# Sampled attention: page blocks turned on VectorE, scores on 32x32 tiles of TensorE

### What is the reference?

```python
def page_step(carry, pages):
    m, l, acc = carry
    c = cache_kv_latent[pages].astype(f32)
    kr = cache_k_rope[pages].astype(f32)
    s = (jnp.einsum('bshc,bpc->bshp', q_lat, c) + jnp.einsum('bshr,bpr->bshp', qr, kr)) * MLA_SCALE
    m_new = jnp.maximum(m, s.max(-1))
    corr = jnp.exp(m - m_new)
    p = jnp.exp(s - m_new[..., None])
    return (m_new, l * corr + p.sum(-1), acc * corr[..., None] + jnp.einsum('bshp,bpc->bshc', p, c)), None
```

### What does the change do?

A page's rows are no longer turned on TensorE. VectorE turns each 32x32 block of `lat` and `rop` in place among its block of partitions (`nc.vector.transpose`, from SBUF to SBUF), in two halves a step: the second half of step t first, then the sums of step t-1, then the first half of step t+1, then the maximum of step t. The queries are copied into `q4`, once for each group of 32 partitions. The scores are 288 products a step, each of 32 partitions, 32 columns and 128 moving elements, on 16 places of the array (four row groups `y`, four column groups `b4`); each row group writes a PSUM bank of its own. On TensorE each step is now done in order: scores, turn of p, values. ScalarE copies both halves of `pT`; GpSimd no longer regroups the rotary rows.

```diff
+    Q = 32
+    CB = CL // Q
+    RH = R // 2
+    HC = RH * Q
...
+        q4 = s.sb("as_q4", [P, CB + 1, NS, Q])
...
-        ropq = s.sb("as_ropq", [P, 2, R, P])
...
-        cT = s.sb("as_cT", [P, 2, 9, BANK])
-        pr = s.sb("as_p", [P, 2 * BANK])
+        latT = s.sb("as_latT", [P, 2, 4, RH * CL])
+        ropT = s.sb("as_ropT", [P, 2, 4, RH * ROPE])
+        pr = s.sb("as_p", [P, R, 4, Q])
...
-        tp = s.ps("as_tp", [P, 3, BANK])
-        sc = s.ps("as_s", [P, 2, BANK])
+        sc = s.ps("as_s", [P, 4, BANK])
         pp = s.ps("as_pp", [P, R, P])
...
+        def spread(copy, blocks):
+
+            for y in blocks:
+                into, of = slice(Q * y, Q * y + Q), slice(0, Q)
+                for x in range(4):
+                    of = slice(Q * x, Q * x + Q)
+                    last = copy(q4[into, x:CB:4, :, 0:W], qlat[of].rearrange("p c (b h) -> p c b h", b=NS))
+                last = copy(q4[into, CB, :, 0:W], k.q0T[NOPE:QK].rearrange("p h b -> p b h"))
+            return last
...
-                def regroup(t):
-                    pool.wait_ge(pages[t % 3], (t // 3 + 1) * (8 * 16))
-                    if t >= 2:
-                        pool.wait_ge(turned, 18 * (t - 2) + 10)
-                    nc.gpsimd.tensor_copy(ropq[:, t % 2].rearrange("p r (b c) -> p b r c", b=4),
-                                          rop[:, t % 3].rearrange("p b (r c) -> p b r c", r=R)).then_inc(regrouped, 1)
...
-                def turn(t, half):
-                    y, r0 = t % 3, 4 * half
-                    if half == 0:
-                        pe.wait_ge(pages[y], (t // 3 + 1) * (8 * 16))
-                    for c in range(9):
-                        g = 18 * t + 9 * half + c
-                        if g >= 3:
-                            chunk_kept(pe, g - 3)
-                        if g % 9 == 0:
-                            pe.wait_ge(regrouped, t + 1)
-                        for r in range(4):
-                            if c == 0:
-                                mine = ropq[:, t % 2, r0 + r, :]
-                            else:
-                                lc, b4 = divmod(c - 1, 4)
-                                mine = lat[:, y, b4, (r0 + r) * CL + lc * P:(r0 + r) * CL + (lc + 1) * P]
-                            last = nc.tensor.transpose(tp[:, g % 3, r * P:(r + 1) * P], mine, k.ident[:])
-                        last.then_inc(turned, 1)
-
                 def score(t, half):
                     q = t % 2
-                    pe.wait_ge(kept_a, 10 * t + 5 * half + 5)
-                    pe.wait_ge(kept_v, 8 * t + 4 * half + 4)
-                    if t:
-                        pe.wait_ge(expd, t)
-                    else:
-                        pe.wait_ge(new_kept, 1)
-                    nc.tensor.matmul(sc[:, half, :], qrb[:, q, :], cT[:, half, 0, :], start=True, stop=False, skip_group_check=True)
-                    for lc in range(2):
-                        for b4 in range(4):
-                            b = 4 * q + b4
-                            last = nc.tensor.matmul(sc[32 * b4:32 * b4 + W, half, :], qlat[:, lc, b * W:(b + 1) * W], cT[:, half, 1 + 4 * lc + b4, :],
-                                                    start=False, stop=(lc == 1), skip_group_check=True)
+                    pe.wait_ge(turned, 2 * t + half + 1)
+                    if half == 0:
+                        if t:
+                            pe.wait_ge(expd, t)
+                        else:
+                            pe.wait_ge(new_kept, 1)
+                            pe.wait_ge(q_spread_a, 1)
+                            pe.wait_ge(q_spread_v, 1)
+                    tile_lat = latT[:, half].rearrange("p b (r c) -> p b r c", r=RH)
+                    tile_rop = ropT[:, half].rearrange("p b (r c) -> p b r c", r=RH)
+                    for cj in range(CB + 1):
+                        for y in range(4):
+                            mine = slice(Q * y, Q * y + Q)
+                            for b4 in range(4):
+                                moving = tile_lat[mine, b4, :, cj * Q:(cj + 1) * Q] if cj < CB else tile_rop[mine, b4]
+                                last = nc.tensor.matmul(sc[Q * b4:Q * b4 + Q, y, half * HC:(half + 1) * HC], q4[mine, cj, 4 * q + b4, :], moving,
+                                                        start=(cj == 0), stop=(cj == CB))
                     last.then_inc(scored, 1)
...
                 def turn_p(t):
                     pe.wait_ge(expd, t + 1)
                     if t:
-                        pe.wait_ge(p_kept_a, t)
-                        pe.wait_ge(p_kept_v, t)
+                        pe.wait_ge(p_kept, t)
                     for r in range(R):
-                        last = nc.tensor.transpose(pp[:, r, :], pr[:, r * P:(r + 1) * P], k.ident[:])
+                        last = nc.tensor.transpose(pp[:, r, :], pr[:, r].rearrange("p y x -> p (y x)"), k.ident[:])
                     last.then_inc(p_turned, 1)
...
+                new_token()
                 for t in range(STEPS):
-                    turn(t, 0)
-                    if t:
-                        turn_p(t - 1)
-                    else:
-                        new_token()
-                    turn(t, 1)
                     score(t, 0)
                     score(t, 1)
-                    if t:
-                        values(t - 1)
-                turn_p(STEPS - 1)
-                values(STEPS - 1)
+                    turn_p(t)
+                    values(t)
...
+                nc.vector.memset(q4[:], 0.0).then_inc(q_cleared, 1)
...
+                spread(nc.vector.tensor_copy, (0, 1)).then_inc(q_spread_v, 1)
...
-                def keep(t, half):
-                    for c in range(1, 9, 2):
-                        g = 18 * t + 9 * half + c
-                        dve.wait_ge(turned, g + 1)
-                        if t:
-                            dve.wait_ge(scored, 2 * (t - 1) + half + 1)
-                        nc.vector.tensor_copy(cT[:, half, c, :], tp[:, g % 3, :]).then_inc(kept_v, 1)
-
-                def keep_p(t):
-                    dve.wait_ge(p_turned, t + 1)
+                def turn(t, half):
+                    y = t % 3
+                    if half == 0:
+                        dve.wait_ge(pages[y], (t // 3 + 1) * (8 * 16))
                     if t:
-                        dve.wait_ge(pv_done, t)
-                    nc.vector.tensor_copy(pT[:, 4:8, :], pp[:, 4:8, :]).then_inc(p_kept_v, 1)
+                        dve.wait_ge(scored, 2 * (t - 1) + half + 1)
+                    for b4 in range(4):
+                        nc.vector.transpose(latT[:, half, b4, :], lat[:, y, b4, half * RH * CL:(half + 1) * RH * CL])
+                        last = nc.vector.transpose(ropT[:, half, b4, :], rop[:, y, b4, half * RH * ROPE:(half + 1) * RH * ROPE])
+                    last.then_inc(turned, 1)
...
+                keep_new()
                 for t in range(STEPS):
                     q, x = t % 2, (t // 2) % 2
-                    keep(t, 0)
+                    if t == 0:
+                        turn(t, 0)
+                    turn(t, 1)
                     if t:
-                        keep_p(t - 1)
                         total(t - 1)
-                    else:
-                        keep_new()
-                    keep(t, 1)
-                    dve.wait_ge(scored, 2 * t + 1)
-                    nc.vector.reduce_max(mh[:, 0:1], sc[:, 0, :], AX_X).then_inc(halfmax, 1)
+                        collect(t - 1)
+                    if t + 1 < STEPS:
+                        turn(t + 1, 0)
                     dve.wait_ge(scored, 2 * t + 2)
-                    nc.vector.reduce_max(mh[:, 1:2], sc[:, 1, :], AX_X).then_inc(halfmax, 1)
-                    dve.wait_ge(halfmax, 2 * t + 2)
-                    nc.vector.scalar_tensor_tensor(out=m[:, q, 1 - x:2 - x], in0=mh[:, 0:1], scalar=m[:, q, x:x + 1], in1=mh[:, 1:2],
-                                                   op0=ALU.max, op1=ALU.max).then_inc(maxed, 1)
+                    nc.vector.tensor_reduce(mh[:], sc[:, :, 0:R * Q], AX_XY, ALU.max).then_inc(halfmax, 1)
+                    dve.wait_ge(halfmax, t + 1)
+                    nc.vector.tensor_tensor(m[:, q, 1 - x:2 - x], mh[:], m[:, q, x:x + 1], ALU.max).then_inc(maxed, 1)
                     dve.wait_ge(maxed, t + 1)
                     nc.vector.tensor_scalar(nm[:, q, x:x + 1], m[:, q, 1 - x:2 - x], -MLA_SCALE, None, ALU.mult).then_inc(negated, 1)
-                    if t:
-                        collect(t - 1)
-                keep_p(STEPS - 1)
                 total(STEPS - 1)
...
-                def keep(t, half):
-                    for c in range(0, 9, 2):
-                        g = 18 * t + 9 * half + c
-                        act.wait_ge(turned, g + 1)
-                        if t:
-                            act.wait_ge(scored, 2 * (t - 1) + half + 1)
```

(62 more changed lines are left out.)

### What does the profiler show before the change?

The page is one execution under the profiler, slowest core; times in us unless marked ns, Lnnn a source line. Parts: engine busy times, 40 slices in busy tenths (PEclk is TensorE's granted clock), DMA queues, the critical chain, the costliest instruction groups (busy, mean ns, idle before and its releaser), DMA issues. The chain is left out here.

```text
span 2634.8 us, 48106 instructions
## 1 busy us (share of the span) xinstructions
PE 2423.4 (92%) x19566; PEld 1899.0 (72%) x19566; DVE 1170.0 (44%) x2273; ACT 857.8 (33%) x1783; POOL 659.4 (25%) x705
## 2 busy tenths in 40 slices
PE   6999999999799999699999998899989959999991
PEld 5999999999688888445666665666653538888871
DVE  6375664332257776335555555444442441111115
ACT  5157741141123232225455554344421111111112
POOL 0220000011145555133333331444420120010103
PEclk9999999999789999799999999899999969999996
DMA  4572233334344533310000000767636038999876
GB/s 144 167 241 72 89 104 105 112 127 142 104 131 114 150 96 95 113 45 25 26 25 26 25 25 20 274 238 279 242 120 226 33 119 287 320 329 319 320 278 218
DMA packets 184202, 390.22 MB, mean 148 GB/s; under 512 B 35489, under 2 KB 127045, under 8 KB 163118
## 3 DMA queue, kind: packets, MB, share of 16 engines
q1 hardware_dynamic: 148509, 236.82, 27.3%
q0 software_dynamic: 35504, 150.71, 15.7%
HBM read 306.54 MB, written 89.85 MB: 150 GB/s over the span
## 5 line engine op out<-in xcount | busy, mean ns | idle before, releaser
L136 PE MATMUL pi_acc<-hT_hi,pi_w_hi 128*128 128x352 f32 (+1 forms) x1152 | 378.3, 328 | 0.0
L136 PE MATMUL pi_acc<-hT_lo,pi_w_hi 128*128 128x352 f32 (+1 forms) x1152 | 371.3, 322 | 0.0
L136 PE MATMUL pi_acc<-hT_hi,pi_w_lo 128*128 128x352 f32 (+1 forms) x1152 | 371.3, 322 | 0.0
L136 PEld LDWEIGHTS pi_acc<-hT_hi,pi_w_hi 128*128 128x128 f32 x1152 | 217.2, 189 | 4.0 <-issue 3.8
L136 PEld LDWEIGHTS pi_acc<-hT_lo,pi_w_hi 128*128 128x128 f32 x1152 | 217.0, 188 | 4.0 <-issue 3.8
L136 PEld LDWEIGHTS pi_acc<-hT_hi,pi_w_lo 128*128 128x128 f32 x1152 | 216.9, 188 | 0.0
L1657 PE MATMUL at_sc<-at_keyT,at_qT 96*128 96x512 f32 (+5 forms) x480 | 161.1, 443 | 3.2 <-POOL at_qT L1587 2.3
L1913 ACT ACTIVATE at_p<-at_sc,at_nm 16x16 f32<-16x16 f32 (+5 forms) x144 | 100.7, 699 | 155.4 <-DVE at_nm L1776 154.3
L2704 PEld LDWEIGHTS ex_gu<-ex_xT,wg 128*128 128x128 f32 x1056 | 132.8, 201 | 19.7 <-issue 19.7
L1774 DVE TENSOR_REDUCE at_mx<-at_sc 16x1 f32<-16x16 f32 (+5 forms) x144 | 101.3, 704 | 95.8 <-PE at_sc L1661 94.8
L2429 PE MATMUL po_acc<-po_w,po_mix 128*128 128x512 f32 (+1 forms) x288 | 128.5, 600 | 10.3 <-DMA po_w<-w_out 10.3
(11 more groups left out here) (498 smaller groups left out, 4624.2 us busy)
## 6 DMA issues: line engine op xcount, KB each, us to landing
wg<-w_gate SPq DMA_DIRECT2D x33, 1024.0 KB, 6.0
wu<-w_up SPq DMA_DIRECT2D x33, 1024.0 KB, 8.2
wd<-w_down SPq DMA_DIRECT2D x33, 1024.0 KB, 8.6
pi_piece<-w_in SPq DMA_DIRECT2D x64, 384.0 KB, 3.4
expert_out<-pi_zero POOLq DMA_DIRECT2D x33, 512.0 KB, 12.0
expert_out<-ex_y SPq DMA_DIRECT2D x33, 512.0 KB, 8.6
projT<-pi_xr POOLq DMA_DIRECT2D x24, 524.0 KB, 3.2
convT<-pi_yn POOLq DMA_DIRECT2D x24, 512.0 KB, 2.9
```

Of the source, the lines that this page charges most:

```text
L136: last = nc.tensor.matmul(out, lhs[a], rhs[b], start=(start and i == 0), stop=(stop and i == 2))
```

### How long did it take before?

| what | before |
|---|---|
| median of 3 runs | 2644.51 us |
| lowest and highest | 2638.78 and 2644.97 us |
| span of the profiled execution | 2634.8 us (its own time is not listed apart from the three) |
| mean granted clock of TensorE | 0.956 of full speed |
| busy, TensorE matmul / VectorE / ScalarE / GpSimd | 92% / 44% / 33% / 25% |
| sampled attention, first turn of its weights to its last output product | 1644.1 to 1971.2 us |

### Faster or slower?

Run time went up by 7.8%.

The changed kernel takes 2848.68 us (median of 4 runs, 2842.29 to 2853.36) against 2643.49 us for the kernel before, a ratio of 1.0781 with a 95% interval of 1.0762 to 1.0799. It is 205 us slower. The profiled execution took 2847.35 us, with a span of 2845.6 us and a mean granted clock of 0.891.

The account below looks back on a forecast made before the run. The bound was each step's serial chain from exponential through values, scores and VectorE's turn to maximum: 17.3 us, or 20 to 21 at fallen clock. 15 times 2.1 us, less 4, gave about +28: 2668 us, range 2612 to 2735.

Parts of the forecast that it names:

- the overlap on TensorE is lost: In each step, maximum, exponential, turn of p and values now stand ahead of the next step's scores; 17.3 us at full clock.
- the clock falls in the pauses: TensorE pauses some 7 us a step; if its clock falls, turn of p doubles (+1.0 us), values lose about 2 us.
- VectorE's turn of one half costs 5.6 us: Four latent and four rotary turns of the next step's first half, after its scores and ahead of the maximum: 5.6 us.
- the price of the scores: 576 matmul records a step; from new-token records about 7 ns apart, 2.2 us a half if all 16 places overlap.
- the forecast step of 20 to 21 us: Length of one loop step if the clock falls at each pause, against 18.35 us before and 17.3 at full clock.
- The worse case that the prediction named: In the scores, only four places overlap: some 7.7 us a half, kernel passes 2730 us; no separate chance given.
- its own sum: Whole kernel: 15 steps times 2.1 us more, less 4 us at the ends, about +28 us; 2668 us predicted.

### Why was the prediction right in direction and wrong in size?

The main cause of the 205 us is the number of small instructions that the scores give TensorE. A step has 288 score products, which leave 576 matmul records and 576 weight loads in the trace, and TensorE ran out of instructions in the middle of them. With the same elements in half as many products (and the order that this needs) the kernel took 2692.3 us, with that order alone 2852.4; with the same elements in twice as many products 3094.8. The trace shows how it comes about: in the step that was read, 273 pairs of a weight load and a matmul run without a pause, and then the scores go on in stretches of 128 pairs, with pauses that no semaphore explains between them. In 15 steps these pauses are 115.4 us, 7.7 us a step, and a step grew by 13.

That the pauses are waits for instructions is read from the count and from the times. A step of the changed kernel has 576 + 8 + 64 = 648 record pairs (scores, turn of p, values). Fifteen steps are 9,720 pairs, and 9,720 / 128 = 75.9; the instruction queue brought 76 packets in that stretch. With half the products it is 5,400 / 128 = 42.2, and 42 packets came; with twice the products 18,360 / 128 = 143, and 144 came. The count shows the size of a block; the times of the packets in the trace show that TensorE waits for them:

| pause of TensorE in one step, us | instruction packet, start to end, us | from its end to TensorE's next pair, us |
|---|---|---|
| 1807.02 to 1809.97 | 1807.48 to 1808.46 | 1.51 |
| 1812.88 to 1816.18 | 1813.69 to 1814.69 | 1.49 |
| 1818.99 to 1819.92 | 1817.33 to 1818.43 | 1.49 |

All 51 pauses of over 0.5 us in the scores of these 15 steps end 1.23 to 1.60 us after the end of an instruction packet, and so do, within 1.20 to 1.62 us, all 351 in the scores of the changed kernel and the six kernels made from it. Of all moments of the 15 steps, only about 7% lie so.

The page loads make the pauses longer: with them left out the pauses fell from 115.4 to 65.3 us and the kernel to 2773.7 us. The packets took as long with the page loads as without (median 1.02 and 0.98 us), but those that ended a pause started later: at the median 0.05 us before TensorE paused, and 1.16 us before it without the page loads. The Trainium skill, "Runtime: NRT & Kernel Launch", section "Instruction fetch mechanics", states that instructions are refilled in blocks of 256 while the current ones run, and that crossing a block is mostly hidden. The block agrees with the count here; that it is hidden does not hold in this stage, where the pauses are 7.7 us a step.

Point by point:

- That the overlap on TensorE is lost and each step runs in order was right: the turn of p waits for the exponential in every step.
- That the clock falls in the pauses was right, and its size too. The turn of p was forecast at about 2.1 us and took 1.97; the values were forecast to lose 2 us and took 5.3 to 6.5 over the 16 steps instead of 3.64. With the pauses around the turn of p filled by products that no result reads, both came back to their old times, but the kernel went only to 2837.5 us. The direction was forecast from this loss of some 3 us a step. It is real, but most of the slowdown has a reason that the prediction did not have, so the direction came out right in part by luck.
- That VectorE's turn of one half costs 5.6 us was right (5.4 us). That it stands on the path was not: it runs beside the second half of the scores, which took 10.5 us.
- The step that failed is the price of the scores. It was taken from 32 records of the new token that start 7 ns apart, and gave 2.2 us a half if the 16 places overlap. The sum took one half and VectorE's turn behind it, 7.8 us, with the second half hidden under the turn. In one step of the trace the two halves took 8.6 and 10.5 us, 19.1 together: 11.3 us more, which with the forecast step of 20 to 21 us makes up the measured 31.3 to within 1 us. Two things were missing from the price. The records that it was read from have one moving element, and the scores' have 128: these started 16.5 ns apart at a granted clock of 1.00 and 18.8 ns at 0.50, even where no pause fell between them. And no term stood for the supply of instructions: three pauses, 7.2 of the 19.1 us, came on top.
- The worse case that the prediction named, only four places at a time and 7.7 us a half, came near the 8.6 and 10.5 us but for another reason. At half clock 8 turns of 128 elements on the whole array take 1.97 us, about 0.25 us each; 128 such records in fours would be some 8 us, and the stretch of 128 took 2.81. The places do overlap.
- The forecast time lies some 4 us below its own sum: 2644.5 and 28 us make 2672, and 2668 was forecast. That changes nothing here.

Not settled is what the 53 us are made of that remain with half the products. A step of it is 21.3 us against 18.35 before; its trace shows one pause of about 2 us, the turn of p and the values at a low clock, and the chain in order. Filling the pauses around the turn of p did not recover it (2697.2 us): the waits for VectorE's 11 us of turns grew from 9.1 to 29.0 us in 15 steps, and the filling products took 3.7 to 6.5 us where the pause had been 3.1. Nor is it shown what sets the 16.5 ns between two pairs. Twice the elements in each raised it to 19.7 ns only, at the same granted clock, so the streamed elements are the smaller part of it. And the runs show that page loads make instruction packets start later, but not why.

### What carries over to other kernels?

When a change cuts large products into small ones, count the instructions as well as the elements: a rate read from a few dozen of them, with other shapes, need not hold for a thousand. Look for stretches of equal length between idle times that end in "issue", and set their number and their times against the packets of the instruction queue. If they agree, as here, expect fewer and longer products to help, a faster clock to help little, and what else the DMA engines carry at that time to matter.

### What did the runs show of the hardware?

- VectorE turned 128x1024 elements in 32x32 blocks in 1.20 us, and 128x128 in 0.27 us.
